# Twelve sums of normed quarters moved from VectorE to GpSimd in the opening of an MLP

## The edit

The twelve sums of normed quarters of each layer (products 1, 6 and 7, four tiles each) are made by GpSimd, with a semaphore of their own; VectorE keeps the weight sums, the tiles' differences and all low halves. The slots, their order and the waits for them stay; ScalarE waits for a sum on the semaphore of the engine that made it. GpSimd also waits for the last tile's difference before its first sum. The core of the diff:

```diff
@@ -496,6 +496,17 @@
         split_at = {item: n for n, item in enumerate(splits)}
         summed = [item for item in splits if item[0] != "left" or PRODUCTS[order[item[1]][1]].left[1] is not None]
         sum_at = {item: n for n, item in enumerate(summed)}
+
+
+        by_pool = [item for item in summed if item[0] not in ("left", "tile")]
+        by_dve = [item for item in summed if item[0] in ("left", "tile")]
+
+        def wait_sum(eng, item):
+            if item in by_pool:
+                eng.wait_ge(s.pool_sum_ready, by_pool.index(item) + 1)
+            else:
+                eng.wait_ge(s.sum_ready, by_dve.index(item) + 1)
+
         temp_of = lambda item: temp[:, sum_at[item] % TEMPS, :].rearrange("p (k n) -> p k n", k=4)
         here = lambda t: slice(t * P, (t + 1) * P)
 
@@ -528,7 +539,7 @@
 
         def split_high(act, item):
             if item in sum_at:
-                act.wait_ge(s.sum_ready, sum_at[item] + 1)
+                wait_sum(act, item)
             if item[0] == "left":
                 g, i = order[item[1]]
                 act.wait_ge(w1_loaded[g % 2], 16 * (g // 2) + 16)
@@ -936,7 +947,20 @@
 
             @block.gpsimd
             def _(pool):
+                def right_sum(item):
+
+
+                    kind, t = item
+                    (a, b), op = PRODUCTS[kind].right
+                    first, second = raw_z(a[1] * HT + t)[:, a[0]], raw_z(b[1] * HT + t)[:, b[0]]
+                    pool.wait_ge(s.tile_hi, 2 * (HT + t) + 2)
+                    wait_sum(pool, ("tile", NT - 1))
+                    temp_free(pool, item)
+                    pool.tensor_tensor(temp_of(item), first, second, op).then_inc(s.pool_sum_ready, 1)
+
                 out_gpsimd(pool)
+                for item in by_pool:
+                    right_sum(item)
                 for m in range(NT, 2 * NT):
                     rstd(pool, m)
 
@@ -1272,13 +1296,6 @@
                         left_sum(dve, t)
                     elif kind == "tile":
                         tile_lows(dve, t)
-                    else:
-
-                        (a, b), op = PRODUCTS[kind].right
-                        first, second = raw_z(a[1] * HT + t)[:, a[0]], raw_z(b[1] * HT + t)[:, b[0]]
-                        dve.wait_ge(s.tile_hi, 2 * (HT + t) + 2)
-                        temp_free(dve, item)
-                        dve.tensor_tensor(temp_of(item), first, second, op).then_inc(s.sum_ready, 1)
 
                 def chunk_sum(n):
                     if len(terms(n)) == 2:
@@ -1316,7 +1333,8 @@
                 sum_of(("left", 4))
                 sum_of(("left", 5))
                 for n in range(split_at["tile", 7], split_at["left", 14]):
-                    sum_of(splits[n])
+                    if splits[n] not in by_pool:
+                        sum_of(splits[n])
                     split_low(dve, splits[n - 2])
                 split_low(dve, splits[split_at["left", 14] - 2])
                 split_low(dve, splits[split_at["left", 14] - 1])
```

More of the change, by code:

```diff
@@ L443, in dense @@
                                   "shift_ready", "centred", "scaled", "normed", "z_stored0", "z_stored1", "z_stored2", "h_loaded0", "h_loaded1",
-                                  "z_turned", "tile_hi", "tile_lo", "sum_ready", "split_hi", "split_lo", "w1_loaded0", "w1_loaded1",
+                                  "z_turned", "tile_hi", "tile_lo", "sum_ready", "pool_sum_ready", "split_hi", "split_lo", "w1_loaded0", "w1_loaded1",
                                   "multiplied", "copied2", "copied5", "copied1", "relu12", "relu21", "ready12", "ready21",
@@ L542, in split_low, with temp_free @@
             dve.tensor_tensor(low, source(item), high.bitcast(F32), MINUS).then_inc(s.split_lo, 1)
-        def temp_free(dve, item):
+        def temp_free(eng, item):
             n = sum_at[item]
             if n >= TEMPS:
-                dve.wait_ge(s.split_lo, split_at[summed[n - TEMPS]] + 1)
+                eng.wait_ge(s.split_lo, split_at[summed[n - TEMPS]] + 1)
         def left_sum(dve, p):
@@ L597, in turn_z @@
                 pe.wait_ge(s.tile_lo, before + 1)
-                pe.wait_ge(s.sum_ready, sum_at["tile", before] + 1)
+                wait_sum(pe, ("tile", before))
             for half, bank in enumerate(turn_banks(t)):
@@ L957, in multiply @@
                         if i in (1, 6):
-                            pe.wait_ge(s.sum_ready, sum_at["tile", NT - 1] + 1)
+                            wait_sum(pe, ("tile", NT - 1))
                             pe.wait_ge(s.tile_lo, NT)
@@ L1073, in activate @@
                     else:
-                        act.wait_ge(s.sum_ready, sum_at[7, HT - 1] + 1)
+                        wait_sum(act, (7, HT - 1))
                         for stored, n in zip(z_stored, (48, 48, 32)):
```

## The computation

```python
mix = jnp.concatenate([y_a, y_b, y_c, y_d], axis=-1) @ w_out[l]
h = layer_norm(DEEPNORM_ALPHA * h + mix, ln1_g[l], ln1_b[l])
ff = jnp.square(jax.nn.relu(h @ w_mlp1[l])) @ w_mlp2[l]
h = layer_norm(DEEPNORM_ALPHA * h + ff, ln2_g[l], ln2_b[l])
```

## The kernel as it stood

| | |
|---|---|
| time, median of 3 runs | 2830.21 us (2826.83 to 2832.01) |
| profiled execution | 2827.01 us, span 2825.2 us |
| TensorE matmuls busy | 2654.1 us, 94% of the span |
| VectorE busy | 1894.0 us, 67% |
| ScalarE busy | 1285.3 us, 45% |
| GpSimd busy | 308.5 us, 11% |
| granted TensorE clock, mean | 0.981 of full speed |

### One profiled run, no edit

How to read it: one execution, slowest core, us unless ns; L and a number is a source line. 1 busy time by engine, 2 the same in 40 slices (tenths; PEclk the granted TensorE clock), 3 DMA queues, 4 the chain that set the end, 5 groups by cost and what they waited for, 6 DMA issues and landing times. The chain is left out here.

```text
span 2825.2 us, 39315 instructions
## 1 busy us (share of the span) xinstructions
PE 2654.1 (94%) x14644; PEld 2270.2 (80%) x14644; DVE 1894.0 (67%) x2993; ACT 1285.3 (45%) x2327; POOL 308.5 (11%) x304
## 2 busy tenths in 40 slices
PE   5999989888989999999999999897989899999997
PEld 5899868777868887888888998686878688878886
DVE  5654546576778776786856444566766877758778
ACT  3422236666355554433433222557643555543343
POOL 3121213111000000000012212221110000000000
PEclk9999999999999999999999999899999999999999
DMA  4223233102325545997621233330032355479865
GB/s 166 71 68 99 87 89 87 38 1 83 112 71 164 151 141 194 387 314 245 225 87 41 76 100 97 93 90 1 1 126 83 98 164 154 142 266 363 290 230 186
DMA packets 256563, 387.11 MB, mean 137 GB/s; under 512 B 40760, under 2 KB 129272, under 8 KB 256376
## 3 DMA queue, kind: packets, MB, share of 16 engines
q1 hardware_dynamic: 256376, 384.61, 42.0%
HBM read 287.73 MB, written 96.83 MB: 136 GB/s over the span
## 5 line engine op out<-in xcount | busy, mean ns | idle before, releaser
L2868 DVE TENSOR_TENSOR att_el<-att_ET,att_eh 128x512 fp32r<-128x512 f32 (+1 forms) x228 | 152.6, 671 | 118.4 <-ACT att_eh L2808 117.3
L636 POOL TENSOR_TENSOR norm_rstd<-norm_var,norm_power 128x1 f32<-128x1 f32 x32 | 28.9, 902 | 1468.0 <-DVE norm_var L616 1468.0
L2808 ACT ACTIVATE att_eh<-att_ET 128x512 fp32r<-128x512 f32 (+1 forms) x228 | 132.8, 583 | 122.1 <-PE att_out L2743 61.7
L1618 PE MATMUL mix_acc<-mix_whi,x_hi 128*128 128x256 f32 (+1 forms) x640 | 185.4, 290 | 0.0
L990 PE MATMUL dense_tr<-mlp_w,mlp_a 128*128 128x512 f32 x448 | 175.1, 391 | 6.0 <-DVE mlp_w L1294 6.0
L1620 PE MATMUL mix_acc<-mix_whi,x_lo 128*128 128x256 f32 (+1 forms) x640 | 180.0, 281 | 0.0
L1619 PE MATMUL mix_acc<-mix_wlo,x_hi 128*128 128x256 f32 (+1 forms) x640 | 179.9, 281 | 0.0
L2714 PE MATMUL att_ET<-ident,att_E 128*128 128x128 f32 (+1 forms) x880 | 141.2, 285 | 36.4 <-ACT att_E L2799 22.4
L991 PE MATMUL dense_tr<-mlp_w,mlp_a 128*128 128x512 f32 x448 | 174.4, 389 | 0.0
L992 PE MATMUL dense_tr<-mlp_w,mlp_a 128*128 128x512 f32 x448 | 174.3, 389 | 0.0
L990 PE MATMUL dense_acc<-mlp_w,mlp_a 128*128 128x512 f32 x448 | 174.3, 389 | 0.0
(11 more groups left out here) (431 smaller groups left out, 7802.6 us busy)
## 6 DMA issues: line engine op xcount, KB each, us to landing
mlp_w_raw<-w_mlp SPq DMA_DIRECT2D x124, 512.0 KB, 6.2
blocks<-h SPq DMA_DIRECT2D x32, 1792.0 KB, 8.7
mlp_a_raw<-blocks SPq DMA_DIRECT2D x72, 512.0 KB, 4.7
mlp_raw<-w_mlp SPq DMA_DIRECT2D x66, 512.0 KB, 6.0
ahead<-w_in SPq DMA_DIRECT2D x20, 1024.0 KB, 6.5
mlp_temp<-blocks SPq DMA_DIRECT2D x38, 512.0 KB, 4.7
residual<-h SPq DMA_DIRECT2D x32, 512.0 KB, 2.9
h<-residual SPq DMA_DIRECT2D x32, 512.0 KB, 6.8
```

Source lines behind the costliest of these rows:

```text
L1618: pe.matmul(out, xh, whi[b][:, k, 0:n], start=(k == 0), stop=False)
L2808: act.activation(eh[0:kw, k % RING, cols], ET[0:kw, nth[x] % 2, cols], ACT.Copy).then_inc(s.high_ready, 1)
L2868: dve.tensor_tensor(el[0:kw, k % RING, cols], ET[0:kw, nth[x] % 2, cols], eh[0:kw, k % RING, cols].bitcast(F32), ALU.subtract).then_inc(s. ...
```

## A guess before measuring

Product 7's four sums were taken to set the opening's time: on GpSimd their last low half ends at 824.1 to 824.6 us against 824.65, gaining 0 to 1 us in all; forecast 2829.7 us, range 2825.5 to 2834 us.

## On the chip

New time over old: 1.0029, so close to no change.

The kernel got slower: a median of 2836.89 us (2835.18 to 2841.36, 10 runs) against 2829.20 us before (2826.83 to 2833.05, 10 runs). The ratio is 1.0029, with a 95% interval of 1.0021 to 1.0037, so 6 to 10 us were lost.

The account below looks back on a forecast made before the run.

Parts of the forecast that it names:

- The step that failed: MLP opening, product 7: GpSimd makes the four sums one behind the other, 1.2 to 1.3 us each, ending at 822.6 to 823.1 us.
- the start of product 7's sums stays where it is: MLP opening: ScalarE waits for product 1 until 814.67 us, so the low half freeing product 7's first slot still ends at 817.84 us.
- the eight sums that the prediction took for free: MLP opening, products 1 and 6: moving their sums to GpSimd was counted as costing nothing; only product 7's four set the time.
- VectorE's freed time before product 7 turns into waiting: MLP opening: time VectorE saves before product 7's sums, at 0.69 us a sum moved, becomes waiting.
- the predicted 0 to 0.5 us: MLP opening: VectorE's later queue starts 0 to 0.5 us sooner in each layer, 0 to 1 us in all.
- the slower case: MLP opening: GpSimd and VectorE slow each other over memory; 2 us a sum, 2.7 us later per layer, 2835.5 us; slower: 0.13.
- The prediction's first price: Price for GpSimd's sums in the MLP opening: 1.31 us for this shape, measured elsewhere.
- The second price: Price for GpSimd's sums in the MLP opening: 2.37 us for twice the width, measured elsewhere.

## Looking back

### Why the prediction was wrong

The prediction was 2829.7 us (2825.5 to 2834), no change that counts; measured were 2836.89 us against 2829.20 us, 0.3% slower. It named what happened, GpSimd and VectorE slowing each other over the same memory, as the one way to be slower, with 2835.5 us, but gave "slower" a chance of only 0.13.

The main cause: in this opening a sum on GpSimd and a subtraction or sum on VectorE with both operands in SBUF don't run side by side. VectorE's low halves that started while one of GpSimd's sums ran took 1.52 to 1.79 us in place of 0.69 us, and GpSimd's sums themselves took 1.57 to 1.75 us. Take the stretch of the opening from the first matmul of product 5 to that of product 3 in the third group of weight columns, 47.35 us long before in the first layer. There VectorE did 12 operations fewer and was yet busy for 46.33 us in place of 42.33 us. The 55 operations that were left take 35.08 us where GpSimd doesn't disturb them (the run that only writes, below). So each sum that moved saved VectorE 0.60 us, (42.33 - 35.08) / 12, and cost its other operations 0.94 us, (46.33 - 35.08) / 12. The stretch got 3.72 and 3.83 us longer in the two layers, 7.55 us against the 7.69 us between the medians.

Two runs show that it is this and not GpSimd's slowness or the hand-over. With GpSimd's sums replaced by writes of the same slots, nothing read, and all waits left as they were, the low halves took 0.69 us and the kernel 2828.86 us against 2828.51 us before (ratio 0.9992 to 1.0009). With the kernel before and twelve additional GpSimd sums in each opening that nothing uses, it took 2854.94 us against 2828.51 us: 13 us in each layer, 1.1 us for each of them.

Point by point:

- The step that failed: GpSimd's sums were priced at 1.2 to 1.3 us, from rows of other stages, and VectorE's low halves beside them were left, without a word, at 0.69 us. The slowing of one engine by the other thus stood in the sum at nothing. Measured were 1.57 to 1.75 us for a sum on GpSimd, and 0.94 us on top for VectorE with each of them.
- With it failed the claim that the start of product 7's sums stays where it is, because ScalarE waits there for TensorE's product 1. With VectorE's operations at up to 1.79 us, the sums and low halves of products 1 and 6 fell behind TensorE: the first matmul of product 6 came 21.20 us after the start of the stretch in place of 18.55 us. With only product 7's sums on GpSimd the stretch got 1.08 and 1.24 us longer; some 2.6 us of each layer's loss thus come with the eight sums that the prediction took for free. This is the larger part.
- That VectorE's freed time before product 7 turns into waiting was right, but for a kernel without this contention: in the run that only writes, VectorE waited 4.10 us in one place for a high half behind TensorE's product 1. That the stretch got 0.3 to 0.8 us shorter there, near the predicted 0 to 0.5 us, is partly luck: a pair of writes took 1.05 us, less than the sum that the prediction had priced, and VectorE then waited 0.47 and 0.83 us for a load of weights that the prediction left out.
- The size given for the slower case, 5.3 us in all, was near the 7.7 us by luck: it took 2 us a sum, where 1.7 us were measured, and left out the loss ahead of product 7. The two errors partly cancel: in the changed kernel product 7's sums cost 1.4 us in each layer, not 2.7 us.

The profile before could have told it. The prediction's first price, 1.31 us, came from eight sums in the attention. This is one group of four, and VectorE beside it, in the trace of the kernel before:

```profile
423.61 5.10 POOL L2618 TENSOR_TENSOR att_u<-att_raw,att_peT 128x512 f32<-128x512 f32 x4 [2.76 <-DMA att_raw<-projections_T]
425.47 0.69 DVE L2868 TENSOR_TENSOR att_el<-att_ET,att_eh 128x512 fp32r<-128x512 f32 x1 [0.42 <-ACT att_eh L2808]
```

VectorE subtracts there too, but one operand, att_ET, is written by TensorE and lies in PSUM: both engines keep their pace. The second price, 2.37 us for 1024 columns, was that of an addition on GpSimd in the embedding at the start of the kernel, with VectorE beside it:

```profile
40.93 1.22 DVE L222 TENSOR_TENSOR h<-h,emb_gain 128x1024 f32<-128x1024 f32 x1
...
42.52 2.39 POOL L271 TENSOR_TENSOR h<-h,emb_bias 128x1024 f32<-128x1024 f32 x1
42.80 1.29 DVE L233 TENSOR_TENSOR x_lo<-emb_tr,x_hi 128x512 fp32r<-128x512 f32 x2 [0.66 <-ACT x_hi L285]
...
46.15 2.40 POOL L271 TENSOR_TENSOR h<-h,emb_bias 128x1024 f32<-128x1024 f32 x1 [1.23 <-DVE h L222]
46.73 1.29 DVE L233 TENSOR_TENSOR x_lo<-emb_tr,x_hi 128x512 fp32r<-128x512 f32 x2 [0.66 <-ACT x_hi L285]
47.94 1.69 DVE L222 TENSOR_TENSOR h<-h,emb_gain 128x1024 f32<-128x1024 f32 x1
```

The subtractions beside GpSimd have one operand in PSUM (emb_tr): two take 1.29 us, as they do without it. The last line is a multiplication with both operands in SBUF. It started while GpSimd's addition ran until 48.55 us, and took 1.69 us, where the other seven of its kind, none of them beside such an addition for more than its last 0.06 us, took 1.21 to 1.22 us. Both prices were thus measured mostly beside VectorE work of another kind than that of the MLP's opening, where the low halves subtract one SBUF tile from another.

The Trainium skill states this rule in "SBUF — State Buffer", section "Who interferes with whom": a VectorE instruction with two SBUF inputs contends with a GpSimd instruction that reads SBUF, and not with one that only writes it. The runs agree on both halves: up to 1.79 us beside sums that read, 0.69 us beside memsets. The same page of the Trainium skill, section "SBUF: two separate sides", says that whichever of the two starts first gets the shared port pair for its whole instruction and the other blocks. The sums that nothing uses fit this in the main: started 0.03 us ahead, GpSimd took its undisturbed 1.29 us, and VectorE 1.81 us, 1.12 us more than alone.

Left open: an opening in which VectorE's operands lie in PSUM while GpSimd reads SBUF was not tried in this place; only the rows of the embedding and of the attention show that pair.

### What to carry to other kernels

Before moving elementwise work from VectorE to GpSimd, look at what VectorE does meanwhile: where its operations had both operands in SBUF, the two engines took turns, and a sum of 128x512 that saved VectorE 0.60 us cost its other operations 0.94 us. Take the price of an operation on GpSimd only from rows where the neighbours are of the same kind, and look there at the neighbours' longest durations as well as at the operation's own. Such work costs even where nothing waits for GpSimd: 1.1 us a sum here.

### What the runs showed of the hardware that was not expected

Two engines that take turns settled into a common pace: in a row of sums on GpSimd those behind the second start 1.69 to 1.70 us apart (814.07, 815.77 and 817.46 us), and VectorE's low halves beside them every 1.70 us, the sum of the 1.1 us that GpSimd held VectorE up and the 0.60 us at which VectorE's operations follow one another alone. GpSimd's memset of 128x512 took 0.52 us and left VectorE's operations as they were, at 0.69 us.
